# Eight down-projection tiles loaded among the gates, branches and outputs, and the other fourteen four up tiles earlier

### Which function is being tuned?

```python
# x (1, 1024, 1024) f32; D_MODEL = 1024, 8 + 8 heads of 64, D_FF = 2816
h = rms_norm(x, g_mix)
proj = h @ w_in                      # q, k, v of two branches, forget logits, two gates
y_sb = merge_heads(stick_breaking_attention(q_sb, k_sb, v_sb)) @ w_o_sb
y_fx = merge_heads(forgetting_attention(q_fx, k_fx, v_fx, log_f)) @ w_o_fox
mixed = gates[:, :, 0] * y_sb + gates[:, :, 1] * y_fx
x = x + mixed @ w_out
h = rms_norm(x, g_ffn)
u = causal_depthwise_conv(h @ w_up, conv_w, conv_b)     # width 3
gate, val = u[..., :D_FF], u[..., D_FF:]
x = x + (silu(gate) * val) @ w_down
```

### Which lines change?

Down tiles 0 to 7 are loaded behind gates 8 (two), 10, 12 and 14 and branches 1, 4 and 7; tile f of the other fourteen behind up tile f-4. TensorE's order is the same. GpSimd makes the low parts of the first two, VectorE those of the rest, and the splits of the eight stand between the attention, the gates and the branches. The slots of x are taken from the last key on instead of from the first branch on. The load of own x goes from SyncE's queue, where it stood ahead of output 1, to ScalarE's, behind the halo's last output.

```diff
+DOWN_BEHIND = [("gate", 8)] * 2 + [("gate", 10), ("gate", 12), ("gate", 14), ("branch", 1), ("branch", 4), ("branch", 7)]
+EARLY_DOWNS = len(DOWN_BEHIND)
+DOWN_BEHIND += [("up", 1, f - 4) for f in range(EARLY_DOWNS, FT)]
...
-ITEMS += [("w", w) for w in range(4, NW)]
+for _w in range(4, NW):
+    if ORDER[_w][0] != "down":
+        ITEMS += [("w", _w)]
+    ITEMS += [("w", WIDX["down", f]) for f in range(FT) if DOWN_BEHIND[f] == ORDER[_w]]
@@ def splitter(i)
+    if kind == "w" and ORDER[n] in (("down", 0), ("down", 1)):
+        return "pool"
@@ SyncE
-                if i == ITEM_OF_W[WIDX["out", 1]]:
-
-                    sp.wait_ge(hq_picked, 2)
-                    sp.dma_start(x_own, xt[:, :, OWN0:S].rearrange("k p t -> p k t")).then_inc(x_own_in, 16)
                 load(i)
@@ ScalarE
                         elif slot_of(w)[0] == "x":
-                            act.wait_ge(w_used, WIDX["branch", 0])
+                            act.wait_ge(w_used, WIDX["k", 2 * PAIRS - 1] + 1)
...
                 k_out(p, 1)
-                if p + 1 < 2 * PAIRS:
-                    high_through("k", p + 1)
+                high_through(*(("k", p + 1) if p + 1 < 2 * PAIRS else ("down", 1)))
...
             fx_weights(FX_HALO)
+            high_through("down", 2)
             act.preload_act_table_set("sigmoid_and_others")
             half_sum(b)
...
             for m in range(6):
                 sigmoid(m)
+            high_through("down", 3)
             halo_copy(FX)
             for m in range(6, 12):
                 sigmoid(m)
             halo_out(FX)
+            act.dma_start(x_own, xt[:, :, OWN0:S].rearrange("k p t -> p k t")).then_inc(x_own_in, 16)
             for m in range(12, 2 * KT):
                 sigmoid(m)
+            high_through("down", EARLY_DOWNS - 1)
@@ VectorE
             head_out(b)
+            low_through("down", 2)
             gate(13)
             halo_weights(FX)
             gate(14)
+            low_through("down", 3)
             gate(15)
             halo_copy(FX)
             halo_out(FX)

             for m in range(KT):
+                if m in (1, 3, 5):
+                    low_through("down", 4 + m // 2)
                 t = y_tmp[m % 4]
...
+            low_through("down", EARLY_DOWNS - 1)
             dve.wait_ge(x_own_in, 16)
```

### Where does the old version spend its time?

The page is one execution under the profiler, slowest core; times in us unless marked ns, Lnnn a source line. Parts: engine busy times, 40 slices in busy tenths (PEclk is TensorE's granted clock), DMA queues, the critical chain, the costliest instruction groups (busy, mean ns, idle before and its releaser), DMA issues.

```text
span 476.6 us, 7647 instructions; the slowest of 8 cores (469.2 to 476.6 us)
## 1 busy us (share of the span) xinstructions
PE 459.3 (96%) x2998; PEld 403.8 (85%) x2998; DVE 278.1 (58%) x500; ACT 241.3 (51%) x410; POOL 33.1 (7%) x34
## 2 busy tenths in 40 slices
PE   7999999999999999999999999989899999999995
PEld 6788778878888897999887868888899999999993
DVE  2591345898797977341454646553323676667674
ACT  4781246688778958241444535435034454444452
POOL 1000001120220520020020200000000000000000
PEclk9999999999999999999999999989999999999998
DMA  7872011260202121121053442832899999999961
GB/s 211 261 254 107 1 52 38 64 238 11 88 1 88 53 81 46 45 89 44 1 163 103 133 133 82 212 108 92 263 341 336 306 336 316 297 333 299 329 248 44
DMA packets 21763, 74.45 MB, mean 156 GB/s; under 512 B 2352, under 2 KB 3776, under 8 KB 21728
## 3 DMA queue, kind: packets, MB, share of 16 engines
q1 hardware_dynamic: 20400, 69.45, 44.2%
q10 hardware_dynamic: 1328, 4.52, 3.4%
HBM read 73.40 MB, written 0.56 MB: 155 GB/s over the span
## 4 chain that ended last, share of the span: by engine, by line
PE 66%; DVE 17%; DMA 9%; ACT 4%; issue 2%; SPq 1%; ACTq 0%; DVEq 0%
PE scores L410 13%; PE project L410 12%; PE turn_and_values L828 5%; DMA cum<-neg_cum_forget 4%; DVE prob L1322 3%; PE project L449 3%; PE project L448 3%; PE project L447 3%; PE project L415 3%; PE project L417 3%; PE project L416 3%; PE turn_and_values L535 3%; DMA raw<-in_wall 2%; DVE prob_turned L1358 2%; DVE prob L1328 2%
## 5 line engine op out<-in xcount | busy, mean ns | idle before, releaser
L447 PE MATMUL project<-x_split,ring_h 128*128 128x512 f32 x112 | 44.5, 397 | 0.0
L449 PE MATMUL project<-x_split,ring_l 128*128 128x512 f32 x112 | 43.9, 392 | 0.0
L448 PE MATMUL project<-x_split,ring_h 128*128 128x512 f32 x112 | 43.8, 391 | 0.0
L410 PE MATMUL project<-own_x_scaled,raw 128*128 128x130 f32 x336 | 41.8, 282 | 0.0
L410 PEld LDWEIGHTS project<-own_x_scaled,raw 128*128 128x128 f32 x336 | 40.8, 197 | 0.4
L410 PEld LDWEIGHTS scores<-token_scale,raw 128*128 128x128 f32 x336 | 39.2, 190 | 0.7
L410 PE MATMUL scores<-token_scale,raw 128*128 128x130 f32 x336 | 39.7, 274 | 0.0
L396 POOL TENSOR_TENSOR ring_l<-raw,ring_h 128x1024 fp32r<-128x1024 f32 x10 | 28.2, 2828 | 127.3 <-ACT ring_h L880 127.3
L1209 ACT ACTIVATE prob<-stage,cols 128x128 f32<-128x128 f32 x44 | 19.3, 486 | 29.3 <-DVE stage L1612 29.3
L415 PE MATMUL project<-ring_h,x_split 128*128 128x256 f32 (+1 forms) x112 | 33.5, 299 | 0.1
L417 PE MATMUL project<-ring_h,x_split 128*128 128x256 f32 (+1 forms) x112 | 33.0, 294 | 0.0
(11 more groups left out here) (252 smaller groups left out, 1030.2 us busy)
## 6 DMA issues: line engine op xcount, KB each, us to landing
raw<-in_wall SPq DMA_DIRECT2D x105, 512.0 KB, 5.8
attn_out<-in_wall SPq DMA_DIRECT2D x9, 512.0 KB, 6.2
raw<-in_xt SPq DMA_DIRECT2D x8, 512.0 KB, 6.7
cum<-neg_cum_forget ACTq DMA_DIRECT2D x8, 512.0 KB, 4.4
cum<-in_wall SPq DMA_DIRECT2D x8, 512.0 KB, 5.5
prob<-in_xt SPq DMA_DIRECT2D x1, 520.0 KB, 9.3
out<-attn_out ACTq DMA_DIRECT2D x1, 256.0 KB, 2.1
out<-attn_out SPq DMA_DIRECT2D x1, 256.0 KB, 2.0
```

What stands on the lines that cost most here:

```text
L410: mm = pe.matmul(o[:, 0:T], raw[RAW[i]][:, kt * P:(kt + 1) * P], moving[:, kt, :], start=kt == first, stop=kt == last)
L447: pe.matmul(pjb[c], hi[:, kt, :], xh, start=kt == 0, stop=False)
L448: pe.matmul(pjb[c], hi[:, kt, :], xl, start=False, stop=False)
L449: mm = pe.matmul(pjb[c], lo[:, kt, :], xh, start=False, stop=kt == KT - 1)
```

### What were the times without the change?

| | |
|---|---|
| measured time | 478.98 us (three runs, 478.2 to 482.24) |
| profiled execution | 478.4 us; span of its slowest core, the one shown, 476.6 us; the other cores 469.2 to 476.3 |
| busy | TensorE 459.3 us (96%), VectorE 278.1, ScalarE 241.3, GpSimd 33.1 |
| transfers, 280 to 320 us of the span | 41% of the transfer engines' time, 121 GB/s |
| transfers, 340 to 440 us | 97 to 99%, 314 to 329 GB/s |
| TensorE in 280 to 320, 340 to 360, 460 to 477 | busy 35.8 of 40, 18.5 of 20, 11.6 of 17 us; granted clock 0.96, 1.00, 0.88 |
| weight tiles, 105 loads of 512 KB into the raw buffers | median of 5.8 us from issue to landing |
| own x, one load of 520 KB | 9.3 us |

### Faster or slower?

New time over old: 1.0357, so slower.

The kernel after takes 496.98 us (median of four runs, 494.76 to 497.75) against 479.11 us before (478.20 to 482.24): ratio 1.0357, 95% interval 1.0323 to 1.0391, so 17.9 us slower. The profiled execution's slowest core spans 495.9 us, the other cores 482.5 to 494.0.

The account below looks back on a forecast made before the run. The prediction took TensorE to set the pace around the change, waiting only at the end; 479.0 plus 9 us lost among branches and outputs minus 3.6 us gained gave 484.4, forecast as 484.0 us, range 475.5 to 490.0.

Parts of the forecast that it names:

- the direction: Whole kernel: slower, at chance 0.52, against 0.35 for the same and 0.13 for faster.
- these buffers and tiles: Among the branches: six raw buffers rotate, branch 3 waits for down 4's low part, gate 15 for down 2's; branch 3 7.3 us late.
- the moved bytes: Thirteen microseconds of transfers leave the last stage, said not to be bound by them; no cost was entered where they go.
- the sum of the loss: Branches to outputs: about 8 us lost by output 1's start, plus 1 us for a lower clock, 9 us in all.
- the clock: After the idle stretch among the branches: a lower clock costs another 1 us.
- gate 15's lateness: Gate 15 waits for down 2, behind a half sum and a table load, put at 3 us.
- the 5 us: Branches to output 1: late loads follow through one queue; output 1 starts near 353, not 345.33, about 8 us with gate 15.
- the one idle stretch of the forecast: Among the branches: TensorE idles for late loads, after which a lower clock costs another 1 us.
- The gain: Kernel's end: no loads or splits after the last up tile, so TensorE ends at 469.8 instead of 473.4, about 3.6 us saved.
- The rival, extra bytes alone: Not in the prediction; the experiments' theory B: extra bytes share the transfer engines with cum, gates and branches; no chance given.

### Why the prediction had the direction and the cause, and missed the size

**The main cause, which the runs bear out.** The change made the kernel 17.9 us slower (ratio 1.0357) because an early down tile keeps one of the six raw buffers until its low part is made, late in a fixed program, and the load that follows in that buffer, with all behind it in the queue, is issued too late: down 4 and with it gate 15 behind down 2, branch 3 behind down 4, output 1 and those after it behind down 6. On each of the eight cores TensorE waits 4.2 to 6.6 us for gate 15 and 3.5 to 5.4 us for branch 3. With GpSimd making both parts as each tile lands, all bytes and the order of loads kept, the time from the halo's turn (the small matmul group ahead of gate 15) to gate 15 fell from 5.8 to 0.6 us, gate 15 to the halo's pick (the group between the halves of branch 0) from 8.7 to 6.6, and branches and outputs from 37.4 to 32.1 us. With 15/16 of the early tiles' bytes left unloaded (eight down tiles of the result are then missing) and the late release kept, they stayed at 4.1, 7.9 and 36.5 us. The prediction had named these buffers and tiles, and this holds.

**Second cause, not in the prediction: a cum load on the attention's path.** The cum loads bring a head's summed forget logits to all partitions, 512 KB each. The early tiles put more weight loads beside the last of them, which the attention waits for: 3 on each core from 298 to 308 us before, 4 or 5 after. The load went from 4.5 to 5.9 us, over the cores, to 7.2 to 9.3, and the stretch it stands in, from the last pair's scores to the halo's turn, from 22.1 to 24.8. With the early release, 4 to 7 loads made it 8.8 to 10.8 us and the stretch 27.9; one wait that holds the weights back until it has landed gave 4.5 to 5.0 us and 21.4 us, and took the ratio from 1.0197 (1.0132 to 1.0261) to 1.0028 (1.0010 to 1.0046). The prediction had no term for it: it let the moved bytes cost nothing there, in a stretch where the transfer engines were busy for only 41% of the time. That is an average over a stretch with a transfer on the critical path.

The Trainium skill's page "DMA: Bandwidth & Descriptors", section "Queues, rings and completion order", says that a transfer engine takes turns, packet by packet, between the queues that have work. If each queue got half, 512 KB of cum beside 512 KB of weights at the 232 GB/s of 298 to 308 on core 3 would take 4.5 us, an estimate from that row and the page's rule, however many weight loads are queued. The trace doesn't agree: the cum load, alone on its queue, took 8.5 us there and 10.6 with six loads.

**The step that failed: the sum of the loss, where the clock was put at 1 us and gate 15's lateness at 3.** The prediction added 3 us for gate 15, 5 us more by the time output 1 starts, and 1 us for a lower clock: 9 us. From the halo's turn to the residual, which follows the outputs, the runs showed 15.4 us, in the mean over the cores: gate 15 comes 5.2 us later than before, TensorE's idle time behind it grew by 5.6 us, and its busy time for the same matmuls by 4.7. So the 5 us were nearly right, gate 15 was short by 2 us, and the clock, short by 3.7 us, was the largest miss. Nothing stood in the sum for the cum load, which was worth 2.6 us more. The sum gave 484.4 us, and the forecast 484.0.

How gate 15 came to be so late shows on the slowest core: VectorE ended the low part of down 2 at 326.40, when TensorE was at the halo's turn just ahead of gate 15, and gate 15's tile, behind down 4's in the queue, landed at 332.56, 6.2 us later. A part of it is down 4's transfer: without the bytes of the early tiles gate 15 came 3.5 us late.

**The clock.** On core 3 after the change the granted clock is 1.00 from 322 to 328, where TensorE is busy for 2.87 of 6 us, and 0.72 from 328 to 334. Gate 15's matmuls, which start at 329.28 after 4.41 us of waiting, took 3.43 us; 2.06 before on the same core, at a granted clock of 1.00, 2.4 GHz. Branch 3's, after another wait of 4.46 us, took 3.81 us, 1.96 before; the granted clock from 346 to 352 is 0.50, the lower level, 1.2 GHz. On all eight cores gate 15's took 3.4 to 3.8 us and branch 3's 3.6 to 3.8, and on four of them the matmuls behind branch 3's were slower too (4.96 us instead of 3.75 on the slowest). So there are two such waits, and not the one idle stretch of the forecast, and each cost more than the forecast's 1 us: the busy time grew by 2.1 us behind gate 15 and by 2.5 us among branches and outputs.

**The gain was real and smaller.** The last downs no longer wait: from the first down to the last took 91.6 us on every core, against 93.6 before in the mean. I had forecast 3.6 us from the slowest core of the run before, and there the stretch went from 95.4 to 91.5 us; the mean over the cores is 2.0.

**The rival, extra bytes alone, is refuted as the main cause but has a share.** Taking them away brought the ratio from 1.0357 to 1.0218 (1.0156 to 1.0281); releasing the buffers early brought it to 1.0197; both together to 0.9969 (0.9939 to 0.9998), which is the change's gain without its price. With early release and the cum load first, branches and outputs still took 31.9 us, against 29.3 before. On core 3 SyncE's queue waits 9.4 us there for GpSimd's low parts, and TensorE for three late tiles (1.75, 1.07 and 0.92 us); with the bytes gone too, the queue waits 0.2 us for GpSimd and the stretch takes 29.9 us. That points to the bytes, but the two runs also differ in when the loads start, so it is not shown.

**A rival left open in part.** GpSimd's early parts also take the splits off ScalarE and VectorE, so that run doesn't separate the release of the buffers from that work. The run without the bytes keeps it where the change put it: there the stretch from the last pair's scores to the halo's turn takes 23.1 us, against 22.1 before, so the work can have cost at most about 1 us on the attention's path.

### What carries over to other kernels?

A tile that is loaded early for later use costs its place in the rotation of buffers, for as long as until the instruction that empties the buffer: look up which load follows in that buffer, and when that load is needed. Ask SyncE's waits who releases the loads; a compute engine's late program step in that list is the fault. A low mean share of the transfer engines doesn't make moved bytes free: look for the one transfer that the critical chain waits for, and keep prefetches out of its way (one wait was worth 0.017 of the ratio here).

### What did the runs show of the hardware that I had not expected?

A load alone on ScalarE's queue grows with the number of loads on SyncE's queue: 512 KB took 4.5 to 5.9 us where three loads of 512 KB were issued from 298 to 308, and up to 10.8 us where seven were.

A small operation of VectorE can be held up for as long as one of GpSimd's. With GpSimd making the parts, the timeline of core 3 shows:

```profile
316.70 2.36 POOL L415 TENSOR_TENSOR x_split<-raw,x_split 128x1024 fp32r<-128x1024 f32 x1
316.84 2.36 DVE L1392 TENSOR_TENSOR attn_out<-otmp 64x128 f32<-64x128 f32 x1
```

The 64x128 addition takes 0.28 to 0.29 us in all 16 of its places on this core before. Here it took 2.36 us and ended 0.14 us after GpSimd's. The Trainium skill's page "SBUF — State Buffer", section "Terms", says that VectorE and GpSimd share one pair of ports under a lock, held for the whole instruction, and that the loser blocks; this row agrees. Two of the eight cores show it, and their stretch ahead of the halo's turn is the longest, 30.6 and 30.8 us against 25.4 to 27.6.
